# Output projection without GpSimd, eight rows under way, 16 places in the last norm, two weights cast straight into SBUF

**Profile.** How to read it: one execution, slowest core, us unless ns; L and a number is a source line. 1 busy time by engine, 2 the same in 40 slices (tenths; PEclk the granted TensorE clock), 3 DMA queues, 4 the chain that set the end, 5 groups by cost and what they waited for, 6 DMA issues and landing times.

```text
span 2129.9 us, 28721 instructions; the slowest of 8 cores (2099.8 to 2129.9 us)
## 1 busy us (share of the span) xinstructions
PE 1470.4 (69%) x10604; PEld 916.2 (43%) x10720; DVE 575.8 (27%) x1538; ACT 701.3 (33%) x976; POOL 227.6 (11%) x213
## 2 busy tenths in 40 slices
PE   3898678778777666632997668668577687676820
PEld 2443223334333344522775445446455465454620
DVE  4634455511122522353221111111111121110126
ACT  5614344689996221300221101111111011110135
POOL 0200000000000322601110101101101011010000
PEclk9999789899998876555998888889787798887965
DMA  8999999999999699579999999999999999999946
GB/s 213 121 127 113 107 111 108 121 122 136 151 112 109 102 149 154 171 197 196 195 228 207 204 214 200 201 196 207 223 196 198 205 199 204 196 210 219 177 129 227
DMA packets 64775, 365.09 MB, mean 171 GB/s; under 512 B 7936, under 2 KB 10368, under 8 KB 51328
## 3 DMA queue, kind: packets, MB, share of 16 engines
q0 software_dynamic: 40112, 232.07, 75.1%
q1 hardware_dynamic: 24528, 131.18, 19.8%
HBM read 532.38 MB, written 116.72 MB: 305 GB/s over the span
## 4 chain that ended last, share of the span: by engine, by line
PE 36%; issue 34%; another core or an unknown queue 14%; DMA 9%; POOL 3%; DVE 2%; ACT 2%; SPq 0%; DVEq 0%; ACTq 0%; POOLq 0%
PE ps L661 11%; PE ps L663 11%; PE ps L677 10%; DMA wch<-w_exp 2%; DMA h_rows<-h1b 2%; DMA rt<-moe_acc 1%; DMA xt<-x 1%; DMA xg<-h_rows,idxi 1%; PE ps L599 1%; POOL r L1284 1%; POOL r L1286 1%; DVE junk L1178 1%; POOL w_early L1264 1%; PE ps L646 1%
## 5 line engine op out<-in xcount | busy, mean ns | idle before, releaser
L661 PE MATMUL ps<-xgT,wch 128*128 128x256 bf16 x2048 | 299.1, 295 | 188.8 <-DMA wch<-w_exp 186.7
L863 ACT ACTIVATE sa<-ps 128x256 f32<-128x256 f32 x256 | 98.3, 384 | 848.7 <-PE ps L663 848.6
L1230 DVE TENSOR_TENSOR actT<-ps,sa 128x256 bf16<-128x256 f32 x256 | 108.6, 424 | 849.1 <-ACT sa L863 841.9
L661 PEld LDWEIGHTS ps<-xgT,wch 128*128 128x128 bf16 x2048 | 212.8, 105 | 281.5 <-issue 210.0
L677 PE MATMUL ps<-wch,actT 128*128 128x512 bf16 x944 | 258.3, 398 | 75.9 <-DMA wch<-w_exp 70.4
L663 PE MATMUL ps<-xgT,wch 128*128 128x256 bf16 x2048 | 290.0, 289 | 0.0
L814 ACT ACTIVATE ptb<-ps 128x1536 bf16<-128x1536 f32 x171 | 242.2, 1447 | 20.8 <-PE ps L537 14.5
L663 PEld LDWEIGHTS ps<-xgT,wch 128*128 128x128 bf16 x2048 | 213.2, 104 | 36.5
L677 PEld LDWEIGHTS ps<-wch,actT 128*128 128x128 bf16 x1024 | 102.0, 102 | 151.8 <-issue 86.4
L537 PE MATMUL ps<-qT,kT 96*128 96x512 bf16 x512 | 143.2, 389 | 5.5 <-issue 4.5
L550 PEld LDWEIGHTS ps<-vaug,ptb 128*128 128x128 bf16 x2048 | 76.4, 98 | 131.8 <-issue 131.0
(11 more groups left out here) (214 smaller groups left out, 1614.6 us busy)
## 6 DMA issues: line engine op xcount, KB each, us to landing
wch<-w_exp POOLq DMA_DIRECT2D x40, 2048.0 KB, 72.7
w_early<-w_exp POOLq DMA_DIRECT2D x24, 3072.0 KB, 288.8
wch<-w_early SPq DMA_DIRECT2D x24, 3072.0 KB, 24.3
wch<-w_exp POOLq DMA_DIRECT2D x40, 1024.0 KB, 80.5
xt<-x SPq DMA_DIRECT2D x16, 512.0 KB, 8.1
xe<-x SPq DMA_DIRECT2D x16, 512.0 KB, 61.6
moe_acc<-r SPq DMA_DIRECT2D x16, 512.0 KB, 15.1
rt<-moe_acc SPq DMA_DIRECT2D x16, 512.0 KB, 4.6
```

Of the source, the lines that this page charges most:

```text
L661: pe.matmul(gb[:, 0:CAP], lhsT=T.wgate(sl, k, j), rhs=T.xgT[e_ % 2][:, k, :], start=(k == 0), stop=(k == 7))
L863: act.activation(out=T.sa[ft % 2][:], in_=bank(4 + ft % 2)[:, 0:CAP], func=AF.Silu).then_inc(s["m_sa"], 1)
L1230: dve.tensor_tensor(out=T.actT[ft % 4][:], in0=bank(4 + ft % 2)[:, CAP:2 * CAP], in1=T.sa[ft % 2][:], op=ALU.mult).then_inc(s["m_act"], 1)
```

**Timings so far.**

| | before |
|---|---|
| median of 3 runs | 2140.31 us (2138.25 to 2141.87) |
| the profiled execution, its own time | 2130.94 us |
| its span, slowest core | 2129.9 us (cores 2099.8 to 2129.9) |
| busy share PE / DVE / ACT / POOL | 69% / 27% / 33% / 11% |
| DMA queue of software DMAs (GpSimd's, with cast) | 232.07 MB, 75.1% of the engines' time |
| DMA queue of SyncE | 131.18 MB, 19.8% |
| one cast w_early<-w_exp, issue to landing, median of 24 | 288.8 us |
| xe<-x / moe_acc<-r / h_rows<-h1b, median to landing | 61.6 / 15.1 / 17.4 us |

**Task.**

```python
def reference(x, positions, emb_ln_g, emb_ln_b, w_in, ..., ln2_g, ln2_b):
    h = layer_norm(x, emb_ln_g, emb_ln_b)
    c1 = Q_LORA_RANK             # 384
    c2 = c1 + KV_LORA_RANK       # + 256
    c3 = c2 + QK_ROPE_DIM        # + 32 = 672
    for l in range(DEPTH):       # DEPTH 1, DEEPNORM_ALPHA = 2 ** 0.25
        proj = jnp.einsum('bsd,df->bsf', h, w_in[l])
        attn_out = mla_attention(proj[..., :c1], proj[..., c1:c2], proj[..., c2:c3], positions, ...)
        conv_out = conformer_conv(proj[..., c3:], conv_w[l], conv_b[l], conv_ln_g[l], conv_ln_b[l])
        groups = jnp.concatenate([attn_out, conv_out], axis=-1)
        mix = jnp.einsum('bsf,fd->bsd', groups, w_o[l])
        h = layer_norm(DEEPNORM_ALPHA * h + mix, ln1_g[l], ln1_b[l])
        moe = expert_choice_moe(h, w_router[l], w_gate[l], w_up[l], w_down[l])
        h = layer_norm(DEEPNORM_ALPHA * h + moe, ln2_g[l], ln2_b[l])
    return h

def expert_choice_moe(h, w_router, w_gate, w_up, w_down):
    # 16 experts, each takes its 256 best tokens of the sequence, d_ff 2048
    affinity = jax.nn.softmax(jnp.einsum('bsd,de->bse', h, w_router), axis=-1)
    gates, idx = lax.top_k(affinity.transpose(0, 2, 1), capacity)
    ...
    y = silu(xg @ w_gate) * (xg @ w_up) @ w_down * gates    # scattered back with add
```

**Change tried.** GpSimd computes nothing in the output projection. VectorE computes (z - mean) * gain and then * rstd + bias, both over whole rows of 1024, and ScalarE no longer normalises the tile in place. The router's columns are turned from the rows r1, with its own weights, so that the prepared weights and the row of bias (wrg, brow) are gone. The two bias rows of the projection (bh and bl) are one matmul over 33 partitions instead of two over one. There are 8 instead of 3 buffers of r1 and of h1b, and 9 instead of 7 of x. The latents' weights (wl) and the output projection's (wo) are cast by GpSimd's DMA straight into SBUF; wo is issued behind 17 of the 24 casts, after the second stage. The last norm has 16 buffers in place: all loads are issued first, and the result overwrites the tile that was loaded.

```diff
-NRX = 7
+NRX = 9
 NRZ = 5
-NRS = 3
+NRS = 8
...
 # TensorE
-                pe.matmul(bank(pw), lhsT=T.onesb[0:1, :], rhs=T.bh[0:1, half * 512:(half + 1) * 512], start=False, stop=False)
-                pe.matmul(bank(pw), lhsT=T.onesb[0:1, :], rhs=T.bl[0:1, half * 512:(half + 1) * 512], start=False, stop=True).then_inc(s["e_wo"], 1)
-        t = it - 3
+                pe.matmul(bank(pw), lhsT=T.onesb[0:33, :], rhs=T.bhl[0:33, half * 512:(half + 1) * 512], start=False, stop=True).then_inc(s["e_wo"], 1)
+        t = it - 4
         if 0 <= t < NT:
-            pe.wait_ge(s["f_zn"], t + 1)
+            pe.wait_ge(s["f_r1"], t + 1)
...
-                i_ = pe.transpose(out=T.pst[2][:, k * 128:(k + 1) * 128], in_=T.zt[t % NRZ][:, k * 128:(k + 1) * 128], identity=T.identf[:])
+                i_ = pe.transpose(out=T.pst[2][:, k * 128:(k + 1) * 128], in_=T.r1[t % NRS][:, k * 128:(k + 1) * 128], identity=T.identf[:])
...
-                pe.matmul(lg, lhsT=T.h1T[t % 2][:, k * 128:(k + 1) * 128], rhs=T.wrg[:, k, :], start=(k == 0), stop=False)
-            pe.matmul(lg, lhsT=T.onesf[0:1, :], rhs=T.brow[:], start=False, stop=True).then_inc(s["f_lg"], 1)
+                i_ = pe.matmul(lg, lhsT=T.h1T[t % 2][:, k * 128:(k + 1) * 128], rhs=T.wr[:, k, :], start=(k == 0), stop=(k == 7))
+            i_.then_inc(s["f_lg"], 1)
...
 # ScalarE
-            norm(T.lnC, t % NR, T.zt[t % NRZ], "f_nm", t + 1, "f_zn")
...
 # VectorE
-            neg_mean(T.lnC, t % NR, "f_rs", t + 1, "f_nm")
+            dve.wait_ge(s["f_mv"], 2 * (t + 1))
+            dve.scalar_tensor_tensor(out=T.zt[t % NRZ][:], in0=T.zt[t % NRZ][:], scalar=T.lnC.mv[t % NR][:, 0:1], in1=T.g1[:], op0=ALU.subtract, op1=ALU.mult).then_inc(s["f_u"], 1)
+        t = it - 3
+        if 0 <= t < NT:
+            dve.wait_ge(s["f_u"], t + 1)
+            dve.wait_ge(s["f_rs"], 2 * (t + 1))
+            if t >= NRS:
+                dve.wait_ge(s["f_tr"], t - NRS + 1)
+                dve.wait_ge(s["f_st%d" % (t % NRS)], 32 * (t // NRS))
+            dve.scalar_tensor_tensor(out=T.r1[t % NRS][:], in0=T.zt[t % NRZ][:], scalar=T.lnC.rs[t % NR][:], in1=T.b1[:], op0=ALU.mult, op1=ALU.add).then_inc(s["f_r1"], 1)
...
 # GpSimd
-    pool.dma_start(out=X.wlb, in_=X.w_in[:, 0:672]).then_inc(s["cv_wl"], 16)
-    pool.dma_start(out=X.wob, in_=X.wo, max_dma_last_dim=8192).then_inc(s["cv_wo"], 16)
-    convert(0, len(EARLY))
-
-    pool.wait_ge(s["e_prep"], 4)
-    for t in range(NT):
-        pool.wait_ge(s["f_zn"], t + 1)
-        if t >= NRS:
-            pool.wait_ge(s["f_st%d" % (t % NRS)], 32 * (t // NRS))
-        pool.tensor_tensor(out=T.r1[t % NRS][:], in0=T.zt[t % NRZ][:], in1=T.g1[:], op=ALU.mult).then_inc(s["f_r1"], 1)
-        pool.wait_ge(s["f_r1"], 2 * t + 1)
-        pool.tensor_tensor(out=T.r1[t % NRS][:], in0=T.r1[t % NRS][:], in1=T.b1[:], op=ALU.add).then_inc(s["f_r1"], 1)
+    pool.dma_start(out=T.wl[:, :, 0:672], in_=w_in[:, :, 0:672]).then_inc(s["ld_wl"], 16)
+    convert(0, 17)
+
+    pool.wait_ge(s["bar"], 4 * 2)
+    pool.dma_start(out=T.wo[:], in_=X.wo.rearrange("(k p) f -> p k f", p=128)).then_inc(s["ld_wo"], 16)
+    convert(17, len(EARLY))
+
     pool.wait_ge(s["bar"], 4 * 5)
...
 # SyncE
-    sp.wait_ge(s["cv_wl"], 16)
-    sp.dma_start(out=T.wl[:, :, 0:672], in_=X.wlb.rearrange("(k p) f -> p k f", p=128)).then_inc(s["ld_wl"], 16)
...
-    sp.wait_ge(s["cv_wo"], 16)
-    sp.dma_start(out=T.wo[:], in_=X.wob.rearrange("(k p) f -> p k f", p=128)).then_inc(s["ld_wo"], 16)
...
-    for it in range(NT + 4):
-        t = it
-        if t < NT:
-            if t >= NR:
-                sp.wait_ge(s["z_o"], t - NR + 1)
-            sp.dma_start(out=T.rt[t % NR][:], in_=X.macc[t * 128:(t + 1) * 128, :]).then_inc(s["a_xt%d" % (t % NR)], 16)
-        t = it - 4
-        if 0 <= t < NT:
-            sp.wait_ge(s["z_o"], t + 1)
-            sp.dma_start(out=X.out[t * 128:(t + 1) * 128, :], in_=T.ot[t % NR][:]).then_inc(s["z_ot%d" % (t % NR)], 16)
+    for t in range(NT):
+        sp.dma_start(out=T.rt[t][:], in_=X.macc[t * 128:(t + 1) * 128, :]).then_inc(s[last_tile(t)[0]], 16)
+    for t in range(NT):
+        sp.wait_ge(s["z_o"], t + 1)
+        sp.dma_start(out=X.out[t * 128:(t + 1) * 128, :], in_=T.rt[t][:]).then_inc(s["z_out"], 16)
```

More of the change, by code:

```diff
@@ L243, in __init__ @@
         self.b1 = al("b1", [128, D], F32)
[L244 to L247, removed]
+        self.bhl = al("bhl", [33, D], BF16)
         self.blf = al("blf", [1, D], F32)
@@ L305, in __init__ @@
         ar.release(self.Pm, self.gate, *self.gi, *self.idxf, self.idxi, *self.xg, *self.xgT, *self.yg, *self.sa, *self.actT)
-        ar.release(*self.wch, self.posm, self.ahl, self.aff, self.g1pk, self.b1pk)
+        ar.release(*self.wch, self.posm, self.ahl, self.aff)
         ar.flush()
-        self.rt = [al("rt", [128, D], F32) for _ in range(NR)]
-        self.ot = [al("ot", [128, D], F32) for _ in range(NR)]
+        self.rt = [al("rt", [128, D], F32) for _ in range(NT)]
         self.ja = [al("ja", [128, D], BF16) for _ in range(2)]
         self.jq = al("jq", [128, D], BF16)
-        self.lnD = LnTiles(ar, "lnD", NR)
-        self.sx = [al("sx", [128, 1], F32) for _ in range(NR)]
-        self.sq = [al("sq", [128, 1], F32) for _ in range(NR)]
+        self.sx = [al("sx", [128, 1], F32) for _ in range(NT)]
+        self.sq = [al("sq", [128, 1], F32) for _ in range(NT)]
+        self.znm = [al("znm", [128, 1], F32) for _ in range(NT)]
+        self.zsd = [al("zsd", [128, 1], F32) for _ in range(NT)]
+        self.zrs = [al("zrs", [128, 1], F32) for _ in range(NT)]
     def wgate(self, sl, k, j):
@@ L336 @@
 SEMS = (
-    "bar cv_early cv_wl cv_wo "
-    "z_sum z_mu z_sq z_rs z_u ld_ident ld_const ld_qkv ld_trig ld_cw ld_g0 pool_const dve_w dve_trig act_sin c_trig dg "
+    "bar cv_early "
+    "z_out z_last z_sum z_mu z_sq z_rs z_u ld_ident ld_const ld_qkv ld_trig ld_cw ld_g0 pool_const dve_w dve_trig act_sin c_trig dg "
     "a_mv a_rs a_nm a_xn a_xg a_tr a_hT ld_g2 z_o "
@@ L347 @@
     "d_s d_pt d_pv d_rec d_o d_tr d_aT "
-    "ld_wo ld_e e_prep e_bh e_wrg e_brow e_browd "
-    "e_u e_wo e_z f_mv f_rs f_nm f_zn f_h1b f_tr f_r1 f_h1T f_lg f_nmx f_ex f_aff "
+    "ld_wo ld_e e_prep e_bh "
+    "e_u e_wo e_z f_mv f_rs f_u f_h1b f_tr f_r1 f_h1T f_lg f_nmx f_ex f_aff "
     "ld_tk k_affp k_a8t k_d k_pe k_mask k_mt k_mtok k_pos k_posm k_ahl "
@@ L358 @@
 SLOT_SEMS += ["%s%d" % (n, i) for n in ("m_gd",) for i in range(2)]
-SLOT_SEMS += ["z_ot%d" % i for i in range(NR)]
 def stage_end(eng, s, k):
@@ L365, in stage_end, with last_tile @@
     eng.wait_ge(s["bar"], 4 * k)
+def last_tile(t):
+    if t < NR:
+        return "a_xt%d" % t, 16 * (len(range(t, NT, NR)) + 1)
+    if t < NR + NRX:
+        return "e_xt%d" % (t - NR), 16 * (len(range(t - NR, NT, NRX)) + 1)
+    return "z_last", 16
 def nth_in_slot(c):
@@ L560, in pe_program @@
     stage_end(pe, s, 4)
[L563 to L566, removed]
+    pe.wait_ge(s["ld_e"], 16 * 5)
     pe.wait_ge(s["ld_wo"], 16)
-    pe.wait_ge(s["e_bh"], 3)
+    pe.wait_ge(s["e_bh"], 4)
     for it in range(NT + 5):
@@ L819, in act_program @@
     stage_end(act, s, 4)
-    for it in range(NT + 7):
+    for it in range(NT + 6):
+        t = it
+        if t < NT:
+            rstd(T.lnC, t % NR, "f_mv", t + 1, "f_rs")
         t = it - 2
         if 0 <= t < NT:
-            rstd(T.lnC, t % NR, "f_mv", t + 1, "f_rs")
-        t = it - 4
+            act.wait_ge(s["f_r1"], t + 1)
+            if t >= NRS:
+                act.wait_ge(s["f_st%d" % (t % NRS)], 32 * (t // NRS))
+            act.activation(out=T.h1b[t % NRS][:], in_=T.r1[t % NRS][:], func=AF.Copy, scale=1.0 / ALPHA).then_inc(s["f_h1b"], 1)
+        t = it - 3
         if 0 <= t < NT:
@@ L829, in act_program @@
                 act.wait_ge(s["f_lg"], t - 1)
-            act.activation(out=T.h1T[t % 2][:], in_=T.pst[2], func=AF.Copy).then_inc(s["f_h1T"], 1)
-        t = it - 3
-        if 0 <= t < NT:
-            norm(T.lnC, t % NR, T.zt[t % NRZ], "f_nm", t + 1, "f_zn")
-        t = it - 5
-        if 0 <= t < NT:
-            act.wait_ge(s["f_r1"], 2 * (t + 1))
-            if t >= NRS:
-                act.wait_ge(s["f_st%d" % (t % NRS)], 32 * (t // NRS))
-            act.activation(out=T.h1b[t % NRS][:], in_=T.r1[t % NRS][:], func=AF.Copy, scale=1.0 / ALPHA).then_inc(s["f_h1b"], 1)
-        t = it - 7
+            act.activation(out=T.h1T[t % 2][:], in_=T.pst[2], func=AF.Copy, scale=1.0 / ALPHA).then_inc(s["f_h1T"], 1)
+        t = it - 6
         if 0 <= t < NT:
@@ L876, in act_program @@
         if t < NT:
-            p = t % NR
-            act.wait_ge(s["a_xt%d" % p], 16 * (len(range(p, NT, NR)) + t // NR + 1))
-            act.activation(out=T.ja[t % 2][:], in_=T.rt[p][:], func=AF.Identity, accum_out=T.sx[p][:]).then_inc(s["z_sum"], 1)
+            name, n = last_tile(t)
+            act.wait_ge(s[name], n)
```

(65 more changed lines are left out.)

18 lines of the change are left out of this document (1 added, 17 removed).

**After the run.** Change in run time: -3.2%.

The changed kernel takes 2071.8 us (median of 5 runs, 2064.8 to 2083.3); the ratio to the kernel before, which took 2141.9 us beside it, is 0.968 (95% interval 0.965 to 0.971). That is 70 us or 3.2% less. The profiled execution has a span of 2072.5 us on its slowest core, core 3; the cores lie between 2034.2 and 2072.5. The profiled execution of the kernel before took 2130.9 us, 11 less than the median of its timed runs, so the two traces show less of a gain than the timed runs do.

What follows compares the result with a forecast made beforehand. The path of DMAs, not an engine, was taken to bound the kernel. From 2140 us, 35 for the output projection and 14 for the last norm came off, giving 2091; predicted 2092 us, range 2068 to 2122.

Steps and rivals of the forecast that it cites:

- the main step: Output projection: from row 3 on rows wait for a store to free one of three buffers; waits sum to 97 us.
- GpSimd in the way: Output projection: GpSimd issues casts until 722 us before its first row; off this path, VectorE can begin near 695 us.
- The stage: Output projection: the stage ends near 882 us instead of 917, 35 us less.
- the sum of two terms: Output projection's end: casts end about 855 us, some 10 us sooner; behind them stores drain at 5 us a row.
- The last norm: Last norm: with all loads issued first, ScalarE sets the pace at 3.4 us a tile; 64 instead of 78 us, 14 less.
- All that follows moves forward: Experts behind the output projection: fed by weight DMAs that never pause, the whole sequence moves forward by the same 35 us.
- The other side: GpSimd blocks at wo, landing only after 740 us; stage and seven casts end some 60 us late: 2155 us; slower 0.06.

**Why the time fell by 70 us, and where the prediction was right or wrong.**

The measured 2071.8 us lies in the forecast range of 2068 to 2122, near its lower end. The direction was right, and so was the main step, that rows wait for stores which share the DMA engines with the last casts. Three sizes were too small, one step (GpSimd in the way) was worth nothing, and one term put at no loss came out as 12 us in the traces.

**The main cause.** In the kernel before, the output projection ends 52 us behind the last of the casts that run beside it (866 us and 917.7 us on core 0), because with three buffers of finished rows the computing itself has to wait for stores. While casts run, SyncE's queue, which carries the stores and the loads of x, gets 62 to 65 GB/s, and a row comes through about every 20 us. In the changed kernel eight rows fit, the computing is nearly done when the casts end, and the stage ends 15 us behind them (843 and 857.9). With only the eight buffers taken back to three the distance is 51 us again and the kernel takes 35 us more (ratio 0.984 against 0.968). With the eight buffers, two more of x and SyncE's new order of loads and stores given to the kernel before, the stage ends 14 us behind the casts and the ratio is 0.983. With seven casts fewer, so that none ran beside it, the stage took 142 to 143 us instead of the 180 of core 0, and a store landed after 2.6 us instead of 37. The three parts that were taken back one at a time, the buffers, the order of the casts and the last norm, come to 35, 11 and 22 us: 68 of the 70.

**The casts end earlier.** The second part is the order of the casts. Before, GpSimd stood from 79 to 722 us until its first twenty casts were through, so that the queue ran out of work: the DMA engines were busy for only 39% of 700 to 720 us and 74% of 720 to 740. With wo straight into SBUF and seven casts issued later, these stretches are at 99% and 101%, and the casts end at 843 instead of 866 us. With the old order put back into the changed kernel the casts ended some 18 us later, the stage 13 us later, and the kernel was about 11 us slower, an amount whose interval takes in zero. How much of this is the dry queue, and how much is that wo is no longer written to HBM and read again, was not told apart.

**The arithmetic on VectorE.** The prediction said that the change takes GpSimd off the path, and summed its effect with that of the buffers. The rows computed on GpSimd, with eight buffers and the new order of the casts, gave 0.976 against 0.978: nothing. With three buffers the stage ended 51 us behind the casts with VectorE computing and 52 with GpSimd: nothing again. GpSimd needs 2.4 us for each of two passes, less than the 20 us at which stores drain, and even when it began 50 us late the end followed the casts. That VectorE could begin near 695 us was true (its first row is at 697 us) and worth nothing.

**The stage: 35 us forecast, 49 us in the mean of the cores and 60 on core 0.** The step that was mis-sized was the sum of two terms. The casts were to end at 855 us, 10 us sooner; they ended at 843 us, 23 sooner. And the piled-up stores were to drain for 27 us behind them, at 5 us a row; the stage ended 15 us behind them. Each term gave back 12 us. The second was smaller because the casts do not end all at once: between 820 and 840 us they had only 17% of the engines and stores had 64%, 4.2 MB, or more than five rows of 0.79 MB, ahead of the last cast's landing. Behind it the rest went at 378 GB/s, 2.1 us a row, until 848 us; the last 10 us are a few late packets on less than a fifth of the engines.

**The last norm: 14 us forecast, 22 measured.** The mechanism was right: all loads issued first, ScalarE alone sets the pace. Its pace was estimated at 3.4 us a tile. It is 2.85 us a tile: passes of 1.04 and 1.13 us, two reads of their sums of 0.19 each and two small ones of 0.29 and 0.20, partly overlapped. So the norm takes 57 to 59 us instead of 64. With the old norm alone put back the kernel took 0.010 of its time more, 22 us.

**All that follows moves forward.** Forecast at no loss. The experts' part took 1128 us before and 1140 after in the mean of the cores, 12 us more. In four other versions on a second chip, whose output projection ended anywhere between 838 and 896 us, it took 1108 to 1137 us with no tie to when it began, so the 12 us do not look like a cost of starting early. Part of them may be one execution's difference from another: the profiled execution of the kernel before was 11 us below the median of its timed runs, and on cores 0 and 1 of the changed kernel's the granted clock was 0.80 and 0.79 between 1000 and 1950 us, against 0.86 before; but cores 5 and 6 took as long (1147 and 1148 us) at 0.85. No run settled what they are. They bring 49 + 22 down by 12, to about 59, in the mean of the cores' spans; the slowest core, which is what counts, gained 57 in the profiled executions (2129.9 and 2072.5), core 0 gained 69 (2060.7), and the medians of the timed runs 70. The forecast had some luck in this: on core 0 the stage and the norm gave 25 and 8 us more than was forecast, which alone would have gone below the range.

**The other side.** The danger named was that GpSimd would stand at its cast of the output projection's weights (wo) until after 740 us, so that the stage would end 60 us late; the 2155 us given for it should have been 2091 and 60, or 2151. GpSimd did stand, for 210 us from 404 us on, but behind wo: on core 0 wo was issued at 402.0 us and landed 211.9 us later, at 614 us, 64 us ahead of the first matmul that needs it. The price of standing there is nil, as GpSimd has nothing else to do.

The Trainium skill, in its page DMA: Bandwidth & Descriptors, section Queues, rings and completion order, says that each DMA engine takes turns between the queues that have work, a whole packet at a time. The traces agree: while casts and stores run together, the two queues move the same number of packets, 1971 and 1977 in 90 us before and 1255 and 1252 in 60 us after. A cast's packet holds its engine for about 0.55 to 0.62 us and one of SyncE's queue for about 0.16 to 0.18 (the shares divided by the packets), and so casts have 75% and 81% of the engines' time and the stores and loads 24% and 20%.

One more thing must be read rightly. In the profiled execution of the changed kernel cores 2 and 3 had a lower TensorE clock from the convolution on (on both a mean granted clock of 0.80 of the full 2.4 GHz from 120 to 260 us; in the kernel before 0.97 on core 0 and 0.98 on core 2 from 120 to 230), and reached the output projection 40 to 50 us late, at 720 and 730 us. Their stage still ended at 868 and 876 us, only 10 to 20 us behind the other cores, since the casts had gone on meanwhile.

**What to carry to other kernels.**

When a stage runs beside a long background transfer, find out when that transfer ends and how far behind it the stage ends; only the distance, and the end itself, can be shortened. Enough buffers to finish the computing while stores pile up turned 52 us of distance into 15, while a faster engine for the same work was worth nothing that could be measured. Look at the DMA share by stretches of 20 us for a queue that runs dry although its issuer has more to give.

**What the runs showed of the hardware.**

GpSimd's issue of casts stopped after 20 casts, at 79 us, and went on 643 us later, when the last cast of that burst had landed: the longest time to landing of all its casts is 643.3 us. In the changed kernel it stopped behind 17 casts, wo and two more, and went on at 614.4 us with five issues in 3.8 us; wo had landed at 613.9 us (402.0 and 211.9), the two casts behind it had not. On core 3 it was the same: wo landed at 627.8 us and the issue went on at 628.2. With wo cast into rows again and all casts issued in one go it stopped behind 20 casts and went on at 708.4 us, 0.6 us behind the last one's landing. So in these traces room in the queue came free in large steps and not cast by cast (in the kernel before the first of the 20 had landed at 129 us, and the issue stood until 722). A few DMAs issued apart from the first burst kept the queue from running dry. What sets the steps was not measured.

SyncE's issue of a store, 0.32 us in the median where few stores were under way (in the kernel before, with three buffers, and with seventeen casts), took up to 18 us in the changed kernel, where up to eight rows were waiting. It showed up in the chain of waits as SyncE's own time, though it was the DMA engines that were full.

Casts alone wrote 106 GB/s with the engines 99.7% busy (640 to 680 us, before); plain stores alone moved 384 GB/s at 98% (842 to 847 us, changed kernel, core 1). A cast thus costs between three and four times the engine time for the bytes that it writes, as the packets count them; it reads float32, twice as many bytes.
